# Attention inside a down projection: units taken in steps of two, two and one

### Which function is being tuned?

```python
def one_chunk(c):                      # 64 queries against 9 * 64 keys
    s = jnp.einsum('bqhd,bkhd->bhqk', qb, kb).astype(jnp.float32) * scale + bias
    s = jnp.where(valid[None, None], s, NEG_INF)
    p = jax.nn.softmax(s, axis=-1)
    return jnp.einsum('bhqk,bkhd->bqhd', p.astype(vb.dtype), vb)
...
def swiglu_ffn(x, w_gate, w_up, w_down):
    return (jax.nn.silu(x @ w_gate) * (x @ w_up)) @ w_down
```

### Which lines change?

The units of a head pair are taken in steps of two, two and one (two and two in tile 0). A step is a group of down matmuls, the scores of all units of the next step one behind the other, and then the weighted sums of the units of its own step. The groups of down matmuls become 20, 12 and 8 in a full tile, 20 and 11 in the first, 15, 9 and 7 in the last. ScalarE, VectorE and TensorE walk the same list of steps.

```diff
-    def d_groups(i):
-        if i == 0:
-            return [19 if n % 4 == 0 else 4 for n in range(16)] + [8]
-        if i == NT - 1:
-            return [15 if n % 5 == 0 else 4 for n in range(20)] + [8]
-        return [20 if n % 5 == 0 else 5 for n in range(20)] + [16]
+    def steps(i):
+        per = a_units(i) // 4
+        parts = [(0, 1), (2, 3)] if per == 4 else [(0, 1), (2, 3), (4,)]
+        units_ = [tuple(per * hp + u for u in part) for hp in range(4) for part in parts]
+        sizes = {0: (20, 11), NT - 1: (15, 9, 7)}.get(i, (20, 12, 8))
+        out = [(0, units_[0], ())]
+        for k, weigh in enumerate(units_):
+            out.append((sizes[k % len(parts)], units_[k + 1] if k + 1 < len(units_) else (), weigh))
+        out.append(((HELD if i in (0, NT - 1) else 8) * NFC - sum(o[0] for o in out), (), ()))
+        return out
...
 # TensorE
             def down_attention(s_, st_):
                 i = st_["a"]
-                scores(i, 0)
-                scores(i, 1)
                 m = 0
-                for n, size in enumerate(d_groups(i)):
+                for size, score, weigh in steps(i):
                     for _ in range(size):
                         down_mm(s_, m)
                         m += 1
-                    if n + 2 < a_units(i):
-                        scores(i, n + 2)
-                    if n < a_units(i):
+                    for n in score:
+                        scores(i, n)
+                    for n in weigh:
                         weighted(i, n)
...
 # ScalarE
-                for n in range(a_units(i) + 1):
-                    for dc in chunks_done(i, n):
+                for k, (_, score, weigh) in enumerate(steps(i)):
+                    for dc in chunks_done(i, k):
                         if not st_["hold"]:
                             square_chunk(s_, st_, dc)
-                    if n < a_units(i) and pair_end(i, n):
-                        denominators(i, a_unit(i, n)[0])
-                    if n + 2 < a_units(i):
-                        exp_scores(i, n + 2)
+                    if weigh and pair_end(i, weigh[-1]):
+                        denominators(i, a_unit(i, weigh[-1])[0])
+                    for n in score:
+                        exp_scores(i, n)
...
 # VectorE
+                late, ended = [], None
+                for k, (_, score, weigh) in enumerate(steps(i)):
+                    done = list(chunks_done(i, k))
                     for dc in done:
                         residual(s_, st_, dc)
-                    if n > 0 and pair_end(i, n - 1):
-                        heads_scaled(i, a_unit(i, n - 1)[0])
-                    if n + 2 < a_units(i):
-                        bias(i, n + 2)
+                    if ended is not None:
+                        heads_scaled(i, ended)
+                    ended = a_unit(i, weigh[-1])[0] if weigh and pair_end(i, weigh[-1]) else None
+                    for n in score:
+                        bias(i, n)
                     for dc in late:
                         add_square(nm, dc)
                     late = [] if st_["hold"] else done
-                    if st_["norm"] is not None and 2 <= n < 10:
-                        normed(st_["norm"], n - 2)
+                    if st_["norm"] is not None and 1 <= k < 9:
+                        normed(st_["norm"], k - 1)
```

More of the change, by code:

```diff
@@ L158, in pair_end, with chunks_done @@
         return n % (a_units(i) // 4) == a_units(i) // 4 - 1
-    def d_groups(i):
-        if i == 0:
-            return [19 if n % 4 == 0 else 4 for n in range(16)] + [8]
-        if i == NT - 1:
-            return [15 if n % 5 == 0 else 4 for n in range(20)] + [8]
-        return [20 if n % 5 == 0 else 5 for n in range(20)] + [16]
-    def chunks_done(i, n):
-        g = d_groups(i)
-        return range(sum(g[:n]) // NFC, sum(g[:n + 1]) // NFC)
+    def steps(i):
[8 more added lines that the diff above has]
+        return out
+    def chunks_done(i, k):
+        g = [o[0] for o in steps(i)]
+        return range(sum(g[:k]) // NFC, sum(g[:k + 1]) // NFC)
     with ExitStack() as es:
@@ L638, in down_attention @@
                 i = st_["a"]
-                exp_scores(i, 0)
-                exp_scores(i, 1)
-                for n in range(a_units(i) + 1):
-                    for dc in chunks_done(i, n):
+                for k, (_, score, weigh) in enumerate(steps(i)):
+                    for dc in chunks_done(i, k):
                         if not st_["hold"]:
                             square_chunk(s_, st_, dc)
-                    if n < a_units(i) and pair_end(i, n):
-                        denominators(i, a_unit(i, n)[0])
-                    if n + 2 < a_units(i):
-                        exp_scores(i, n + 2)
+                    if weigh and pair_end(i, weigh[-1]):
+                        denominators(i, a_unit(i, weigh[-1])[0])
+                    for n in score:
+                        exp_scores(i, n)
             def out_projection(s_, st_):
```

### Where does the old version spend its time?

How to read it: one execution, slowest core, us unless ns; L and a number is a source line. 1 busy time by engine, 2 the same in 40 slices (tenths; PEclk the granted TensorE clock), 3 DMA queues, 4 the chain that set the end, 5 groups by cost and what they waited for, 6 DMA issues and landing times.

```text
span 2432.1 us, 32731 instructions; the slowest of 8 cores (2423.7 to 2432.1 us)
## 1 busy us (share of the span) xinstructions
PE 2355.5 (97%) x11104; PEld 1044.2 (43%) x11104; DVE 974.7 (40%) x1542; ACT 875.4 (36%) x1276; POOL 80.1 (3%) x152
## 2 busy tenths in 40 slices
PE   6999999998999999999999999999999999999997
PEld 2444344443434444444444444444444444443443
DVE  2244445533335334353334534345243452424532
ACT  2223435622236322463224622255223552225421
POOL 1000000000000000000000000000000000000000
PEclk9999999999999999999999999999999999999999
DMA  9999798799998999757684454433554334543343
GB/s 180 160 185 187 126 158 159 129 197 204 190 206 162 200 241 222 189 143 212 204 219 142 142 189 168 169 113 127 181 188 156 107 133 175 159 155 107 128 147 122
DMA packets 61616, 406.38 MB, mean 167 GB/s; under 512 B 7184, under 2 KB 7312, under 8 KB 27280
## 3 DMA queue, kind: packets, MB, share of 16 engines
q0 software_dynamic: 21424, 133.47, 34.0%
q1 hardware_dynamic: 40032, 270.81, 32.8%
HBM read 480.05 MB, written 57.67 MB: 221 GB/s over the span
## 4 chain that ended last, share of the span: by engine, by line
PE 86%; DMA 8%; ACT 3%; issue 2%; DVE 1%; ACTq 0%; POOL 0%; SPq 0%; DVEq 0%; POOLq 0%
PE ps L342 23%; PE ps L313 23%; PE ps L321 23%; DMA wr<-wgu 4%; PE ps L487 4%; PE ps L461 3%; PE ps L377 2%; PE ps L413 2%; PE ps L448 2%; DMA scratch<-wr 2%; PE ps L393 1%; ACT rr L601 1%; DMA wr<-wout 1%; PE ps L270 1%; DMA wr<-wd 1%
## 5 line engine op out<-in xcount | busy, mean ns | idle before, releaser
L313 PE MATMUL ps<-hT,wr 128*128 128x512 bf16 x2800 | 666.4, 381 | 13.5 <-DMA wr<-wgu 11.7
L321 PE MATMUL ps<-hT,wr 128*128 128x512 bf16 x2800 | 661.4, 379 | 0.0
L342 PE MATMUL ps<-hid,wr 128*128 128x512 bf16 x2816 | 640.0, 380 | 6.4 <-DMA wr<-wd 6.4
L716 DVE TENSOR_TENSOR hid<-sg,ps 128x512 bf16<-128x512 f32 x352 | 242.1, 688 | 855.4 <-PE ps L321 779.5
L553 ACT ACTIVATE sg<-ps 128x512 f32<-128x512 f32 x352 | 210.1, 597 | 864.0 <-PE ps L313 863.7
L313 PEld LDWEIGHTS ps<-hT,wr 128*128 128x128 bf16 x2800 | 274.1, 98 | 354.9 <-issue 33.0
L321 PEld LDWEIGHTS ps<-hT,wr 128*128 128x128 bf16 x2800 | 273.9, 98 | 330.9 <-issue 2.9
L342 PEld LDWEIGHTS ps<-hid,wr 128*128 128x128 bf16 x2816 | 274.4, 98 | 323.7 <-issue 16.7
L535 ACT ACTIVATE nsq<-xt 128x512 f32<-128x512 f32 x224 | 140.3, 627 | 289.7 <-DVE xt L775 231.9
L622 ACT ACTIVATE PT<-ps,gd 128x1024 bf16<-128x1024 f32 (+3 forms) x156 | 167.4, 1079 | 128.7 <-DVE ps L855 128.5
L775 DVE SCALAR_TENSOR_TENSOR xt<-ps,xt 128x512 f32<-128x512 f32 x128 | 88.5, 691 | 243.3 <-PE ps L342 242.3
(11 more groups left out here) (74 smaller groups left out, 966.9 us busy)
## 6 DMA issues: line engine op xcount, KB each, us to landing
wr<-scratch SPq DMA_DIRECT2D x134, 1024.0 KB, 4.9
wr<-wgu POOLq DMA_DIRECT2D x74, 1024.0 KB, 16.2
wr<-scratch SPq DMA_DIRECT2D x74, 704.0 KB, 4.1
wr<-wd POOLq DMA_DIRECT2D x54, 704.0 KB, 9.7
scratch<-wr SPq DMA_DIRECT2D x28, 1024.0 KB, 14.3
xt<-x SPq DMA_DIRECT2D x7, 2048.0 KB, 17.4
y<-xt SPq DMA_DIRECT2D x7, 2048.0 KB, 11.7
scratch<-wr SPq DMA_DIRECT2D x16, 704.0 KB, 9.4
```

Source lines behind the costliest of these rows:

```text
L313: ins = e.matmul(bank(j % 2), lhsT=w[:, 0, c, lo:lo + 128], rhs=h[:, c, :], start=(c == 0), stop=(c == NDC - 1))
L321: ins = e.matmul(bank(2 + j % 2), lhsT=w[:, 1, c, lo:lo + 128], rhs=h[:, c, :], start=(c == 0), stop=(c == NDC - 1))
L342: ins = e.matmul(bank(dc % 2), lhsT=w[:, fc, :], rhs=hid[:, fc, :], start=(fc == 0), stop=(fc == NFC - 1))
L716: e.tensor_tensor(out=hid[:, j, :], in0=sg[:, j % 2, :], in1=bank(2 + j % 2), op=ALU.mult).then_inc(v_hid, 1)
```

### How fast was the old version?

| what | before |
|---|---|
| median of 3 runs | 2437.01 us (2435.65 to 2437.11) |
| the profiled execution | 2433.66 us |
| its span, slowest core | 2432.1 us (cores 2423.7 to 2432.1) |
| TensorE busy | 2355.5 us, 97% |
| VectorE busy | 974.7 us, 40% |
| ScalarE busy | 875.4 us, 36% |
| granted TensorE clock | 0.994 to 0.996 on all cores |
| scores (L448) busy, matmuls | 59.8 us, 480 |
| weighted sums (L461) busy, matmuls | 92.9 us, 480 |
| exponentials (L622) | 156, one for each unit |

### Faster or slower?

The edit hardly moved the run time (-0.46%).

The changed kernel takes 2426.19 us (median), the kernel before 2437.01 us: 10.8 us less. The ratio is 0.9954 with a 95% interval of 0.9943 to 0.9965.

A forecast was written before the change was run, and what follows sets the result against it. The prediction took TensorE, busy 97% of the span, to bound the kernel everywhere. It summed 2437.0 - 12.2 (fewer entries into scores) + 2.4 (last-tile waits) + 1.3 (queueing, later weight loads) = 2428.5 us, range 2421 to 2435.

The forecast's parts named there:

- The mechanism: In attention steps, TensorE loses time going from one kind of matmul to another: 0.09 us into scores, 0.10 out.
- Both terms of its main sum: Entries into scores on TensorE: 92 instead of 156, 64 fewer, times 0.19 us each, 12.2 us saved.
- lose 0.02 us a unit: Weighted sums on TensorE: 0.45 us for 4 matmuls of 1,024 columns in all, losing only 0.02.
- The slack: A step's second scores need the preceding second exponential: 4.35 us, covered by twenty down matmuls (4.33 plus 0.31), not fifteen (3.25).
- Three waits of 0.8 us: Last tile, at three pairs: about 0.8 us of waiting each behind fifteen down matmuls, 2.4 us added.
- the rival in which VectorE's queue delays the bias additions: VectorE work delays bias additions 0.7 us in each of 28 pairs: 20 us of waits, about 2445 us; slower given 0.09.
- the 1.3 us added for queueing on VectorE and later weight loads: Queueing on VectorE and later weight loads may eat another 1 to 2 us; entered in the sum as 1.3.

### Why was the prediction right?

The main cause: TensorE pays about 0.22 us each time it goes into the scores, whose matmuls use 64 rows, and back to matmuls of 128 rows. The change does this 92 times instead of 148. Seven fewer round trips took 1.54 us from the attention stage of every full tile (55.38 to 53.84 us), 0.22 each.

The prediction was 2428.5 us with a range of 2421 to 2435; 2426.19 us was measured. Step by step:

- The mechanism was right: a round trip from the 128-row matmuls into the scores and back costs TensorE time. With scores and weighted sums taken unit by unit within unchanged down groups, a full tile's stage went back to 55.39 us; with a down matmul put between two weighted sums it stayed at 53.90. With the scores run over all 128 rows, the extra ahead of them vanished (twelve down matmuls 2.59 instead of 2.69 us). The Trainium skill, "TensorEngine Tiling (Array Packing)", section "Key Properties", says that "changing tiling mode (not just tile) drains the TensorE". The traces agree that such a change costs, here 0.10 us on the way in and 0.11 on the way out; that a drain is what costs, no run shows.
- Both terms of its main sum were off, and that they cancel is luck. It counted one round trip for each unit before the change, 156, so 64 fewer, at 0.19 us: 12.2 us. The first two units of each tile already stood side by side, so there were 148, and 56 fell away. The price is 0.22 us: 56 x 0.22 = 12.3. The distances between starts that it read give 0.20 when they aren't rounded. The rest lies in the weighted sums: the prediction saw them lose 0.02 us a unit and left that out, and a full tile's took 8.93 us before and 8.81 after.
- The slack was judged rightly: twenty down matmuls cover the denominators and two exponentials, fifteen in the last tile do not. Three waits of 0.8 us were forecast, three of 0.79 were read. They ate the last tile's gain (47.21 to 47.18 us). In the full tiles no new wait came, so the rival in which VectorE's queue delays the bias additions (2445 us) fell: two units' scores hold TensorE 0.54 us there, and the six stages differ by 0.01 us.
- The term that came out the other way is the 1.3 us added for queueing on VectorE and later weight loads. In the attention stages no such loss shows. In its place old waits shrank: weighted sums waiting for the scaled heads lost 0.5 us in the first tile and about 1.1 in the last. With them the ledger of these stages closes: -12.3 + 2.4 - 0.5 - 1.1, and 0.2 for first scores in the last tile that start 0.06 us late three times, is -11.3 us, the sum over the stages. Outside them about 1.1 us were lost, less than the cores differ by, and whether later weight loads did it stays open.

### What carries over to other kernels?

When matmuls of different row counts alternate on a busy TensorE, count the alternations and read the price from start to start: busy time and idle time both hide it. Put matmuls of one kind behind one another as far as the buffers allow; changes between matmuls that share a row count need no such care (under 0.01 us each between the down projection and the weighted sums here). Then check what the longer steps wait for: with both score buffers turning over together, the matmuls between steps must cover the longest chain on the other engines (here 4.25 us for the denominators and two exponentials, which 20 cover and 15 don't).

### What did the runs show of the hardware?

- Running the scores over all 128 rows doubles their columns and still costs only 1.7 us more per full tile than the changed kernel, and 0.14 us more than the kernel before (55.52 against 55.38 us): with nearly every unit alone, 19 round trips at 0.22 us had cost 4.2 us of the 4.3 that the 64-row scores save by running two heads side by side.
- Scores of one unit hold TensorE 0.32 us and scores of two 0.54: the second unit adds 0.22 us, no more than one matmul of 512 columns takes in a row (0.216). So its four matmuls, each with weights of its own, cost nothing beside their columns, and the extra comes once for each row of scores.
- The loads of the weights (PEld) show where the price appears. First the kernel before, then the kernel with scores over all 128 rows:

```profile
1082.47 0.10 PEld L448 LDWEIGHTS ps<-qn,kT 64*128 64x128 bf16 x2 [0.42 <-issue]
1082.79 0.33 PEld L461 LDWEIGHTS ps<-PT,V 128*128 128x128 bf16 x4 [0.23 <-issue]
```

```profile
1054.19 1.08 PEld L453 LDWEIGHTS ps<-qn,kT 128*128 128x128 bf16 x8
```

With 128 rows throughout, the scores' first load starts 0.21 us ahead of their first matmul (1054.19 against 1054.40), beside the down matmul before it. With 64 rows it starts only with its own matmul (1082.47), and so does the load of the weighted sums behind (1082.79). So a load of about 0.1 us is no longer covered on the way in, nor on the way out. That this is the whole price is not shown.
